# A hybrid attention/Hyena layer on 8 cores: filter without setup block, sine arguments shared between VectorE and ScalarE, loads around the sines' move, and the value split on another engine

## The chip, the cores and the metric

One Trainium2 chip, all 8 cores, each running the same program on its own 256 of the 2048 tokens. There is no exchange between the cores: what a core needs of the other tokens it computes itself. The metric is the device time in microseconds of the slowest core. Below, PE is TensorE, DVE is VectorE, ACT is ScalarE, POOL is GpSimd and SP is SyncE; SPq and ACTq are the DMA queues of SP and ACT.

## What is computed

One layer of a diffusion backbone: a token-mixing part of two branches, neighbourhood attention and a long convolution (Hyena), then a gated convolutional feed-forward. The change touches the making of the Hyena filter and the start of the attention:

```python
def hyena_filter(L, w1, b1, w2, b2, w3, b3, sin_freq, decay):
    ...
    h = jnp.sin(sin_freq[0] * (z @ w1 + b1))
    h = jnp.sin(sin_freq[1] * (h @ w2 + b2))
    h = (h @ w3 + b3).reshape(L, 2, D_HYENA)
    h = (h * jnp.exp(-t[:, None, None] * jnp.abs(decay)[None])).astype(jnp.float32)
    k_circ = jnp.concatenate([h[:, 0], jnp.zeros((1, D_HYENA), jnp.float32), h[:0:-1, 1]], axis=0)
    return k_circ / jnp.sum(jnp.abs(k_circ), axis=0, keepdims=True)
```

The arguments of the sines are large (the frequencies are scaled by 8), so the kernel first takes whole turns off them: the turns are counted by adding and subtracting a large constant (`magic`), and 2 pi, in three parts, is taken off that many times.

In the attention each matrix is split into a high and a low part (`x_hi` as the engine rounds it, `x_lo = x - x_hi`), and each product is three products of those parts.

## The kernel before

The program is a row of phases, each a block of one instruction stream per engine, with a barrier of all engines and a clearing of semaphores between them: `setup_phase`, `filter_phase`, `hyena_input_phase`, `hyena_phase`, `local_phase`, `attention_phase`, `merge_phase`, `up_phase`, `down_phase`. Within a phase each engine runs its stream in the order written, and waits on semaphores.

`setup_phase` (lines 139 to 151) loads three constants: `vec`, `corec` and `mean`.

`filter_phase` (line 154 on). SP loads z, the small weights w1, w2 and hid, and cond, all counted on one semaphore `z_in`, then four of the eight w_mod blocks (1 MB each), the constants of the tile loop, the other four w_mod as their buffers come free, the first 512 tokens (`load_tokens(0)`, 2 MB), the local windows (`load_local`, 8 of 544 KB, three buffers), the second tokens, and, once the sines no longer need the buffer `u`, the first eight weights of the next phase (512 KB each). PE runs the first filter layer on two halves of 1024 columns, then, for each half, a product for the modulation (`modulation(c)`, 16 matmuls) and the half's second layer. DVE makes each sine's argument in seven instructions (lines 510 to 516, a chain in which each waits for the one before): scale and shift out of PSUM, turn count, unshift, three parts of 2 pi, clamp. ACT takes the sine. The second layer's sines of one half of the partitions go straight to `sines`; the other half is moved there by a DMA on ACT's queue (line 416, the move).

Then comes the tile loop: 32 products (line 337, `tile(n)`; two to a tile of 128 lags). ACT makes the decay (line 432), DVE multiplies (line 541, `kc`), ACT takes the magnitude (line 438), POOL sums it (line 297). The first two tiles are stored to DRAM as they are (line 445), the others go through `ksel` (lines 546 and 552) with two buffers, stored by ACT's queue (line 448). The products wait for all four sines (`layer` at 4); the second product also for the move of the first half. After products 6 and 10 PE runs the other two modulations; after 28 it waits for the token squares summed by POOL (line 302) and takes their mean (line 374).

`attention_phase` (line 1558 on). ACT makes the high parts of kx, q, q_rot, the four chunks of k, and v (lines 1773 and 1775). DVE makes the low parts of all but v (line 1826). POOL clears buffers, adds the mask to the halo's bias (line 1646), then to the bias of one unit (head and half of the own tokens) after another (line 1653), and between units 1 and 2 makes the low part of v (line 1651). PE runs the scores of the two halo tokens as each chunk of k is split, then the units' scores. DVE's first logits are the halo's (line 1874).

## Time and profile before

| | us |
|---|---|
| median of 3 runs (lowest, highest) | 1077.47 (1072.65, 1077.61) |
| profiled execution, its own time | 1076.45 |
| its span on the slowest core, core 3 | 1074.7 |
| spans of the eight cores | 1052.9 to 1074.7 |
| filter, from the start to the next phase's first work on core 3 | 0 to 135.23 |
| attention, from its first work to the merge | 658.67 to about 785 |

All rows below are of core 3. A stage is read from its own stretch: what each engine is busy, what it waits for and which wait ends last. The granted clock of TensorE is given as a share: 1.00 is 2.4 GHz, 0.50 is 1.2 GHz.

### The profile page before, as it was taken

The page shows a single profiled execution, that of the slowest core. Times are in us where ns is not written, and L with a number is a line of the kernel's source. Part 1 is how long each engine was busy: PE and PEld are TensorE (multiplying, and loading weights), DVE is VectorE, ACT ScalarE, POOL GpSimd, SP SyncE. Part 2 cuts the span into 40 slices and gives each one's busy share as a digit, 9 for nine tenths or more (in the row PEclk, how much of TensorE's full clock was granted, in tenths as well). Part 3 has the DMA queues.
Part 4 walks back from the last instruction along what each step waited for, and adds up shares of the span by engine and source line. Part 5 has one row for each costly group of instructions (what it writes and reads, how often), then busy time and mean ns, then how long its engine had stood idle before and what let it go on. Part 6 is the DMA issues. An engine that isn't in the chain of part 4 may idle for free. (4 is left out here: it accounts for less than half of the span.)

```text
span 1074.7 us, 13071 instructions; the slowest of 8 cores (1052.9 to 1074.7 us)
## 1 busy us (share of the span) xinstructions
PE 910.7 (85%) x4950; PEld 725.8 (68%) x4950; DVE 712.3 (66%) x1000; ACT 401.8 (37%) x667; POOL 453.4 (42%) x236
## 2 busy tenths in 40 slices
PE   5698479999995899998697996699889499997995
PEld 1122248878883466666597985378769399997995
DVE  5759676878855889996685877567460659666003
ACT  0359453432311322210332104145324366665332
POOL 0058673213000157774123203423044279886782
PEclk9889679999996999999799997589989699999998
DMA  6935820200003423121937773012264145554451
GB/s 179 292 130 154 297 79 1 79 1 1 1 1 90 173 87 117 59 65 54 294 125 221 210 230 122 22 56 67 90 215 118 40 157 180 188 183 157 154 180 40
DMA packets 54663, 131.86 MB, mean 123 GB/s; under 512 B 6269, under 2 KB 12037, under 8 KB 54535
## 3 DMA queue, kind: packets, MB, share of 16 engines
q1 hardware_dynamic: 49591, 119.22, 35.2%
q10 hardware_dynamic: 5010, 11.81, 3.4%
q8 instruction: 39, 0.64, 0.2%
q14 instruction: 23, 0.19, 0.0%
HBM read 122.48 MB, written 5.77 MB: 119 GB/s over the span
## 5 line engine op out<-in xcount | busy, mean ns | idle before, releaser
L1208 POOL TENSOR_TENSOR ring_w_lo<-ring_w_raw,ring_w_hi 128x1024 fp32r<-128x1024 f32 x74 | 180.2, 2445 | 89.3 <-ACT ring_w_hi L1203 88.9
L134 PE MATMUL hyin_acc<-hyin_act_hi,hyin_w_hi 128*128 128x512 f32 x256 | 103.3, 404 | 7.3 <-DVE hyin_act_lo L758 6.3
L1203 ACT ACTIVATE ring_w_hi<-ring_w_raw 128x1024 fp32r<-128x1024 f32 x74 | 78.1, 1058 | 82.8 <-DMA ring_w_raw<-in_w_up 37.1
L134 PE MATMUL up_acc<-ffn_hi,ring_w_hi 128*128 128x258 f32 x352 | 101.3, 288 | 6.8 <-DVE ffn_lo L2190 5.3
L136 PE MATMUL hyin_acc<-hyin_act_hi,hyin_w_lo 128*128 128x512 f32 x256 | 100.9, 394 | 0.0
L135 PE MATMUL hyin_acc<-hyin_act_lo,hyin_w_hi 128*128 128x512 f32 x256 | 100.9, 394 | 0.0
L136 PE MATMUL up_acc<-ffn_hi,ring_w_lo 128*128 128x258 f32 x352 | 100.5, 286 | 0.0
L135 PE MATMUL up_acc<-ffn_lo,ring_w_hi 128*128 128x258 f32 x352 | 100.5, 286 | 0.0
L979 PE MATMUL hy_own<-hy_x_own,hy_w_own 128*128 128x260 f32 x320 | 74.6, 389 | 4.4 <-DMA hy_w_own<-in_w_in 4.4
L979 PEld LDWEIGHTS hy_own<-hy_x_own,hy_w_own 128*128 128x128 f32 x320 | 61.8, 194 | 21.3 <-issue 6.7
L297 POOL TENSOR_TENSOR filt_ksum<-filt_ksum,filt_kabs 128x512 f32<-128x512 f32 x32 | 44.1, 1379 | 69.4 <-ACT filt_kabs L438 67.8
L134 PEld LDWEIGHTS up_acc<-ffn_hi,ring_w_hi 128*128 128x128 f32 x352 | 67.9, 193 | 7.9 <-issue 6.0
L135 PEld LDWEIGHTS up_acc<-ffn_lo,ring_w_hi 128*128 128x128 f32 x352 | 68.1, 193 | 0.0
L136 PEld LDWEIGHTS up_acc<-ffn_hi,ring_w_lo 128*128 128x128 f32 x352 | 67.6, 192 | 0.0
L134 PEld LDWEIGHTS hyin_acc<-hyin_act_hi,hyin_w_hi 128*128 128x128 f32 x256 | 48.8, 191 | 22.5 <-DVE hyin_act_lo L758 9.0
L638 POOL TENSOR_TENSOR hyin_xsum<-hyin_xsum,hyin_sq 128x512 f32<-128x512 f32 x21 | 27.1, 1292 | 82.1 <-ACT hyin_sq L711 80.6
L1208 POOL TENSOR_TENSOR loc_w_lo<-loc_w_raw,loc_w_hi 128x1024 fp32r<-128x1024 f32 x12 | 29.8, 2490 | 65.2 <-ACT loc_w_hi L1203 65.2
L1511 DVE SCALAR_TENSOR_TENSOR loc_wm_and_sum<-loc_wm_and_sum,cond 128x512 f32<-128x512 f32 x56 | 47.1, 840 | 14.7 <-DMA loc_wm_and_sum<-in_w_mod 10.4
L134 PE MATMUL down_acc<-hid_hi,ring_w_hi 128*128 128x256 f32 x176 | 50.9, 289 | 6.0 <-PEq L122 6.0
L135 PEld LDWEIGHTS hyin_acc<-hyin_act_lo,hyin_w_hi 128*128 128x128 f32 x256 | 48.8, 191 | 10.4 <-issue 0.7
L136 PEld LDWEIGHTS hyin_acc<-hyin_act_hi,hyin_w_lo 128*128 128x128 f32 x256 | 48.8, 190 | 10.4
L1121 DVE TENSOR_TENSOR hy_prod<-hy_spec_u,hy_spec_k 128x1024 f32<-128x1024 f32 x28 | 53.4, 1963 | 0.8
(389 smaller groups left out, 2486.5 us busy)
## 6 DMA issues: line engine op xcount, KB each, us to landing
ring_w_raw<-in_w_up SPq DMA_DIRECT2D x44, 512.0 KB, 3.2
loc_wm_and_sum<-in_w_mod SPq DMA_DIRECT2D x64, 256.0 KB, 4.1
ring_w_raw<-in_w_down SPq DMA_DIRECT2D x22, 512.0 KB, 3.4
hy_w_own<-in_w_in SPq DMA_DIRECT2D x20, 512.0 KB, 4.0
filt_wm<-in_w_mod SPq DMA_DIRECT2D x8, 1024.0 KB, 11.0
hy_kc<-scratch_kc SPq DMA_DIRECT2D x9, 512.0 KB, 5.5
att_bias<-in_rpb SPq DMA_DIRECT2D x16, 288.0 KB, 2.7
x_group<-in_x SPq DMA_DIRECT2D x4, 1024.0 KB, 13.7
```

Source lines behind the costliest of these rows:

```text
L134: nc.tensor.matmul(out, w_hi, x_hi, start=first, stop=False)
L135: nc.tensor.matmul(out, w_hi, x_lo, start=False, stop=False)
L136: return nc.tensor.matmul(out, w_lo, x_hi, start=False, stop=last)
L297: nc.gpsimd.tensor_tensor(ksum[:, :], ksum[:, :], kabs[:, n % KABS, :], ALU.add).then_inc(ksum_done, 1)
L638: nc.gpsimd.tensor_tensor(xsum[:, :], xsum[:, :], sq[:, k % 2, :], ALU.add).then_inc(x_used, 1)
L979: last = nc.tensor.matmul(own[:, j % QB, 0:NQ], w_own[:, j % WQ, k, :], x_own[:, k, :], start=(k == 0), stop=(k == KD - 1))
L1121: tt(prod[:, i % 2, n, :], flat(us[:, a, :]), flat(ks[:, b, :]), ALU.mult).then_inc(prods, 1)
L1203: self.nc.scalar.activation(self.hi[:, slot, :, :], self.raw[:, slot, :, :] if there is None else there, ACT.Copy).then_inc(self.hi_done, 1)
L1208: self.nc.gpsimd.tensor_tensor(self.lo[:, slot, :, :], self.raw[:, slot, :, :] if there is None else there, self.hi[:, slot, :, :].bitcast ...
L1511: nc.vector.scalar_tensor_tensor(out, wm[:, n % WM, :], core.cond[:, kk, 0:1], out, ALU.mult, ALU.add).then_inc(mod_step, 1)
```

## The change

It has four parts.

1. `setup_phase` is gone. `vec`, `corec` and `mean`, and also `hid` and `cond`, are loaded in `filter_phase` on ACT's queue, each group with its own semaphore. z comes in two halves, w1 between them; the first layer waits for its half of z and for w1, the second for w2.
2. Two of the seven instructions that make a sine's argument go to ACT: the scale and shift out of PSUM (`take`, with the shift multiplied through beforehand) and the unshift of the turn count (`unshift`). DVE keeps the turn count, the three parts of 2 pi and the clamp, interleaved between the halves. PE runs both halves of the second layer between modulation 0 and modulation 1.
3. The first tokens and two of the eight weights are loaded ahead of the last four w_mod. The local windows, the other six weights and the second tokens are loaded after the sines' move (before: windows and second tokens without regard to it, all weights after it and behind the windows).
4. In the attention the low part of v is made by DVE behind k's chunks. POOL waits for it ahead of its first add.

```diff
-def setup_phase(nc, core):
...
-                sp.dma_start(core.vec[:, :], d["vec"]).then_inc(const_in, 16)
-                sp.dma_start(core.corec[:, :], d["corec"]).then_inc(const_in, 16)
-                sp.dma_start(core.mean[:, :], d["mean"]).then_inc(const_in, 16)
...
         @block.sync
         def _(sp):
-            sp.dma_start(z[:, :], d["z"]).then_inc(z_in, 16)
-            sp.wait_ge(zeroed, 2)
+            for c in range(2):
+                sp.dma_start(z[:, ds(quarter * c, quarter)], d["z"][:, ds(quarter * c, quarter)]).then_inc(z_in[c], 16)
+                if c == 0:
+                    sp.wait_ge(zeroed, 1)
+                    for h in range(2):
+                        sp.dma_start(w1[FEATS * h:FEATS * h + FEATS, ds(64 * h, 64)], d["filt_w1"]).then_inc(w1_in, 16)
             for h in range(2):
-                sp.dma_start(w1[FEATS * h:FEATS * h + FEATS, ds(64 * h, 64)], d["filt_w1"]).then_inc(z_in, 16)
-                sp.dma_start(w2[64 * h:64 * h + 64, ds(64 * h, 64)], d["filt_w2"]).then_inc(z_in, 16)
-                sp.dma_start(hid[64 * h:64 * h + 64, :], d["filt_hid"]).then_inc(z_in, 16)
-            sp.dma_start(cond[:, :, :], d["cond"]).then_inc(z_in, 16)
+                sp.dma_start(w2[64 * h:64 * h + 64, ds(64 * h, 64)], d["filt_w2"]).then_inc(w2_in, 16)
...
+            load_tokens(0, x_in)
+            load_weights(range(2))
             for n in range(WM, 2 * GROUPS):
                 load_mod(n)
-            load_tokens(0)
-            for k in range(KD):
-                load_local(k)
-
-            for h in range(2):
-                sp.wait_ge(x_in[h], 16)
-            load_tokens(1)
             sp.wait_ge(layer, 4)
             for c in range(2):
                 sp.wait_ge(moved[c], 16)
-            for c in range(FIRST):
-                sp.dma_start(core.first_weights(c), d["w_in"][U0 + c]).then_inc(next_x, 16)
+            for k in range(XL):
+                load_local(k)
+            load_weights(range(2, FIRST))
+            load_tokens(1, [next_x, next_x])
+            for k in range(XL, KD):
+                load_local(k)
...
-            pe.wait_ge(z_in, 16 * N_Z)
-            filter_layer(0, 0)
-            filter_layer(0, 1)
+            pe.wait_ge(w1_in, 32)
+            for c in range(2):
+                pe.wait_ge(z_in[c], 16)
+                filter_layer(0, c)
             pe.wait_ge(silu, 1)
+            modulation(0)
+            pe.wait_ge(w2_in, 32)
             for c in range(2):
-                modulation(c)
                 pe.wait_ge(layer, c + 1)
                 filter_layer(1, c)
+            modulation(1)
...
+            def take(n, c):
+                at = ds(quarter * c, quarter)
+                act.wait_ge(mm_layer, 2 * n + c + 1)
+                nc.scalar.activation(h2[:, at], ps_h[:, at], ACT.Identity, bias=shift[:, n:n + 1], scale=hid[:, 2 * n + 1:2 * n + 2]).then_inc(argument, 1)
+
+            def unshift(n, c):
+                at = ds(quarter * c, quarter)
+                act.wait_ge(rounded, 2 * n + c + 1)
+                nc.scalar.activation(turns[:, at], turns[:, at], ACT.Identity, bias=shift[:, 2:3]).then_inc(whole, 1)
...
-            sine(0, 0)
+            for c in range(2):
+                take(0, c)
+            for c in range(2):
+                unshift(0, c)
+            for c in range(2):
+                sine(0, c)
             modulation(0)
-            sine(0, 1)
-            modulation(1)
+            for c in range(2):
+                take(1, c)
+                unshift(1, c)
             act.wait_ge(const_in, 16 * N_CONST)
             nc.scalar.activation(decay[:, :, :], decay[:, :, :], ACT.Abs).then_inc(ready, 1)
             sine(1, 0)
             sine(1, 1)
+            modulation(1)
...
+            for c in range(2):
+                turn_count(0, c)
+            for c in range(2):
+                reduce(0, c)
+                clamp(0, c)
+            turn_count(1, 0)
+            reduce(1, 0, (two_pi_1, two_pi_2))
+            turn_count(1, 1)
+            reduce(1, 0, (two_pi_3,))
+            clamp(1, 0)
+            reduce(1, 1)
+            clamp(1, 1)
...
             pool.wait_ge(const_in, 16 * 5)
+            pool.wait_ge(v_split, 2)
             nc.gpsimd.tensor_tensor(bias_h[:, CTX:], bias_h[:, CTX:], mask_h[:, :], ALU.add).then_inc(halo_bias, 1)
             for u in range(UNITS):
-                if u == 2:
-                    for at, t in value_parts:
-                        pool.wait_ge(split_v, 1)
-                        nc.gpsimd.tensor_tensor(v_lo[at, t, :], v_raw[at, t, :], v_hi[at, t, :].bitcast(F32), ALU.subtract).then_inc(v_split, 1)
...
             for n in range(K_SPLIT, len(parts)):
                 split_low(n)
+            for at, t in value_parts:
+                dve.wait_ge(split_v, 1)
+                nc.vector.tensor_tensor(v_lo[at, t, :], v_raw[at, t, :], v_hi[at, t, :].bitcast(F32), ALU.subtract).then_inc(v_split, 1)
```

## Rows read from the trace of the kernel before

**Rows 1.** Busy time by stage: PE, PEld, DVE, ACT, POOL, clock, DMA share, GB/s

```profile
0.00:135.23 135.23, 91.83 (x224) 27.81 (x224) 95.12 (x112) 67.31 (x97) 55.68 (x49) 0.87 0.68 209
658.67:785.00 126.33, 99.83 (x583) 78.39 (x584) 78.12 (x152) 50.75 (x94) 39.91 (x29) 0.81 0.24 75
```

**Rows 2.** Timeline of the start: start, duration, engine, line, what, [idle before, releaser]

```profile
0.74 0.40 SPq L147 DMA_DIRECT2D vec<-in_vec  x1
5.61 0.37 SPq L231 DMA_DIRECT2D filt_z<-in_z  x1
10.15 0.57 SPq L237 DMA_DIRECT2D filt_cond<-in_cond  x1
12.48 7.19 PE L324 MATMUL filt_ps_h<-filt_z,filt_w 66*128 66x512 f32 x8 [12.48 <-DMA filt_cond<-in_cond]
```

**Rows 3.** Tile view of `u` (arguments and sines): ns min/median/max, first and last start

```profile
L510 DVE TENSOR_SCALAR u<-filt_ps_h,filt_hid x4: 1344/1344/1344, 16.3 to 40.9; 128x1024 f32<-128x1024 f32 x4
L511 DVE TENSOR_SCALAR u<-u x4: 695/696/696, 17.7 to 42.3; 128x1024 f32<-128x1024 f32 x4
...
L513 DVE SCALAR_TENSOR_TENSOR u<-u x4: 1224/1225/1226, 19.1 to 43.7; 128x1024 f32<-128x1024 f32 x4
...
L410 ACT ACTIVATE u<-u x2: 1057/1058/1059, 23.6 to 31.0; 128x1024 f32<-128x1024 f32 x2
```

**Rows 4.** ACT's groups by form: busy us, mean ns, idle before

```profile
L727 ACT ACTIVATE u<-hyin_acc,const,vec 128x512 f32<-128x512 f32 x16 | 12.4, 773 | 0.0
```

**Rows 5.** Timeline of the filter, w_mod's first loads to the tile loop

```profile
10.77 4.33 SPq L243 DMA_DIRECT2D filt_wm<-in_w_mod  x4
...
20.19 9.42 PE L313 MATMUL filt_ps_s<-filt_wm,cond 128*2 128x512 f32 x16 [0.51 <-DMA filt_wm<-in_w_mod]
...
41.44 0.55 ACTq L416 DMA_DIRECT2D filt_sines<-u  x1
...
50.41 2.07 PE L337 MATMUL filt_ps_h<-filt_w,filt_sines 128*128 128x512 f32 x2 [9.63 <-ACT filt_sines L414]
...
53.23 7.06 PE L337 MATMUL filt_ps_h<-filt_w,filt_sines 128*128 128x512 f32 x9 [0.75 <-DMA filt_sines<-u]
```

**Rows 6.** Busy time in two stretches of the tile loop, columns as in rows 1

```profile
75.00:80.00 5.00, 4.85 (x13) 1.00 (x11) 2.73 (x3) 1.83 (x5) 3.04 (x2) 1.00 0.07 28
...
115.00:120.00 5.00, 2.58 (x9) 2.21 (x10) 4.93 (x6) 2.56 (x4) 4.64 (x4) 0.50 1.04 326
```

**Rows 7.** Tile loop: DVE's waits for stores, PE around them, a store's landing

```profile
61.51 7.03 PE L313 MATMUL filt_ps_s<-filt_wm,cond 128*2 128x512 f32 x16
...
63.03 1.31 DVE L541 TENSOR_TENSOR filt_kc<-filt_ps_h,filt_dec 128x512 f32<-128x512 f32 x2 [3.58 <-DMA scratch_kc<-filt_kc]
...
117.42 1.84 PE L374 MATMUL filt_ps_m<-mean,filt_xsum 128*128 128x1 f32 x8 [5.61 <-POOL filt_xsum L302]
...
DVE filt_ksel L546 <- DMA scratch_kc<-filt_ksel: 6.0, 2, 3.3
...
DMA to landing us min/median/max: 2.0/3.3/8.9
```

**Rows 8.** Timeline of the attention's start

```profile
662.08 1.23 DVE L1826 TENSOR_TENSOR q_rot_lo<-q_rot,att_qr_hi 128x1040 fp32r<-128x1040 f32 x1
...
664.27 18.05 DVE L1826 TENSOR_TENSOR kv_lo<-kv,att_k_hi 128x832 fp32r<-128x832 f32 x4
...
664.73 4.12 ACT L1775 ACTIVATE att_v_hi<-kv 128x4096 fp32r<-128x4096 f32 x2
...
670.61 10.82 POOL L1651 TENSOR_TENSOR kv_lo<-kv,att_v_hi 128x4096 fp32r<-128x4096 f32 x2
...
665.44 0.37 PE L1612 MATMUL att_s_ps<-att_kx_hi,att_qh_hi 128*16 128x256 f32 x1 [7.93 <-DVE kv_lo L1826]
...
667.77 0.55 PE L1614 MATMUL att_s_ps<-att_k_hi,att_qh_lo 128*16 128x416 f32 x1
...
685.19 0.41 DVE L1874 CUSTOM_DVE_ANT_0 att_e_h<-att_s_ps,att_bias_h 16x256 f32<-16x256 f32 x1 [2.87 <-PE att_s_ps L1614]
```

More of the change, by code:

```diff
@@ L274, in _ @@
                 sp.wait_ge(x_in[h], 16)
[L275 to L283 removed]
+            sp.wait_ge(next_w, 16 * FIRST)
+            sp.wait_ge(next_x, 32)
         @block.gpsimd
@@ L357, in _ @@
             pe.wait_ge(ready, 3)
+            pe.wait_ge(set_in, 48)
             for n in range(2 * N_T):
@@ L401, in modulation @@
                 nc.scalar.activation(mod_row[:, ds(BANK * g, BANK)], ps_s[0:2, g % 2, :], ACT.Copy).then_inc(mod_out, 1)
-            act.wait_ge(z_in, 16 * N_Z)
-            nc.scalar.activation(core.cond[:, :, :], cond[:, :, :], ACT.Silu).then_inc(silu, 1)
+            for h in range(2):
+                act.dma_start(hid[64 * h:64 * h + 64, :], d["filt_hid"]).then_inc(hid_in, 16)
+            act.dma_start(cond[:, :, :], d["cond"]).then_inc(cond_in, 16)
+            for tile, name in ((core.vec, "vec"), (core.corec, "corec"), (core.mean, "mean")):
+                act.dma_start(tile[:, :], d[name]).then_inc(set_in, 16)
+            act.wait_ge(cond_in, 16)
+            nc.scalar.activation(core.cond[:, :, :], cond[:, :, :], ACT.Silu).then_inc(silu, 1)
+            def take(n, c):
[6 more added lines that the diff above has]
+                nc.scalar.activation(turns[:, at], turns[:, at], ACT.Identity, bias=shift[:, 2:3]).then_inc(whole, 1)
             def sine(n, c):
-                act.wait_ge(wrap, CHAIN * (2 * n + c + 1))
+                act.wait_ge(clamped, 2 * n + c + 1)
                 at = ds(quarter * c, quarter)
@@ L487, in _ @@
             per_chunk = lambda name: vec[:, VEC[name]:VEC[name] + 2 * KH]
-            dve.memset(w3[FILTER_HIDDEN:, :], 0.0).then_inc(zeroed, 1)
+            dve.memset(w3[FILTER_HIDDEN:, :], 0.0).then_inc(w3_zeroed, 1)
+            dve.memset(shift[:, 2:3], -magic).then_inc(shifted, 1)
+            dve.wait_ge(hid_in, 32)
+            for n in range(2):
+                tt(shift[:, n:n + 1], hid[:, 2 * n:2 * n + 1], hid[:, 2 * n + 1:2 * n + 2], ALU.mult).then_inc(shifted, 1)
+            dve.wait_ge(set_in, 48)
             tt(const[:, 0, :], per_chunk("hy_w0"), per_chunk("hy_w1"), ALU.add).then_inc(consts, 1)
@@ L500, in _, with turn_count, reduce, clamp @@
             dve.memset(sines[FILTER_HIDDEN:, :, :], 1.0).then_inc(ready, 1)
[L502 to L516 removed]
+            def turn_count(n, c):
+                at = ds(quarter * c, quarter)
+                dve.wait_ge(argument, 2 * n + c + 1)
+                if n:
+                    dve.wait_ge(layer, c + 1)
+                nc.vector.tensor_scalar(turns[:, at], h2[:, at], float(1 / (2 * np.pi)), magic, ALU.mult, ALU.add).then_inc(rounded, 1)
+            def reduce(n, c, parts=(two_pi_1, two_pi_2, two_pi_3)):
+                at = ds(quarter * c, quarter)
+                dve.wait_ge(whole, 2 * n + c + 1)
+                for part in parts:
+                    chain(nc.vector.scalar_tensor_tensor(h2[:, at], turns[:, at], -part, h2[:, at], ALU.mult, ALU.add))
+            def clamp(n, c):
+                at = ds(quarter * c, quarter)
+                nc.vector.tensor_scalar(turns[:, at], h2[:, at], pi_below, -pi_below, ALU.min, ALU.max).then_inc(clamped, 1)
+            for c in range(2):
+                turn_count(0, c)
+            for c in range(2):
+                reduce(0, c)
[7 more added lines that the diff above has]
+            clamp(1, 1)
             for t in range(N_T):
```

52 lines of the change are left out of this document (16 added, 36 removed).

## Prediction

> **What bounds the kernel now.** Read the spans of the cores first: the slowest of the eight, core 3, sets the time, and its trace is used throughout. Then the busy time by stage. The stages follow each other behind barriers of all engines, so what a stage loses or gains goes into the total. The change touches two of them: the filter, from the start to 135.23 us, and the attention, from 658.67 us [rows 1]. No engine is full in the first (PE 92, DVE 95, ACT 67, POOL 56 of 135 us): it is a chain of waits, and the timeline shows it in three parts.
>
> First, the start. Constants go out at 0.74 us, but z, the first thing the filter needs, only at 5.61 us, behind the setup block and its barrier; PE then waits until 12.48 us, and what releases it is cond, the last of eight transfers counted by one semaphore and issued at 10.15 us [rows 2]. The first filter layer does not read cond. Second, the sines: four passes (two layers, two column halves), each of seven DVE instructions of 1024 elements: 1.34 us from PSUM, three of 0.70, three of 1.23 [rows 3], together 7.1 and with gaps 7.35 us. They follow one another almost without a break from 16.3 us to 48.2 us, the second layer's columns also waiting for a modulation of 9.4 us on PE. Third, the tile loop (32 products with DVE, ACT and POOL behind): its first product starts at 50.41 us, the second waits until 53.23 us for the move of the sines, which was issued at 41.44 us [rows 5] and so took 11.7 us beside a DMA that was full. Later DVE waits twice for its own stores, at the time when the last tokens and the weights are loaded at 326 GB/s [rows 6, 7].
>
> In the attention, DVE splits k_lo in four instructions of 128x832 that take 18.05 us together [rows 8], while the same operation on 1040 elements took 1.23 us just before. What runs beside the slow ones is POOL, with three adds and its own split of v_lo, until 681.4 us.
>
> **The change, step by step, on core 3's times.**
>
> *Start.* z's first half is issued where vec was, at 0.74 us; w1 follows the clearing of w1 and w2 on POOL (about 1.1 us) with two issues of 0.3 and 0.6 us. Cond's issue at 10.15 us released PE 2.3 us later; the same lag behind w1's second issue at about 1.5 us gives 3.8 us. Bounds are 3.8 and 7.6 us (only the 4.87 us of the setup block gained); I take 4.5 us, near the first, since a w1 transfer is of 8 KB as cond's. The six issues put on ACT's queue (hid twice, cond, vec, corec, mean) cost ACT some 3 us, before it has anything else to do; hid lands by about 4 us, ahead of its use. DVE's constants and its clearing of `sines` now wait for vec, end near 11.6 us, and `turn_count` of the first pass queues behind them; it is not needed before 13 us.
>
> *Sines.* Two of seven instructions leave DVE (the scaling out of PSUM and the unshift), so a pass costs it 0.70 + 3 x 1.23 + 0.69 + gaps = 5.3 us. ACT gets them. No row shows `take` (PSUM, 1024 elements, scale and bias); 512 elements so cost 0.77 us [rows 4] and 1024 from SBUF 1.06 us [rows 3]: bounds 1.06 and 1.55, taken 1.25. `unshift` is 1.1 us. No table load comes in: Sin, Copy and Abs already run without one, and Identity runs later behind another table. Followed through the queues:
> PE's first layer is done at 8.3 and 11.9 us (3.8 and 7.2 us after its start, as now). ACT: take 0 to 9.5, take 1 to 13.15, unshift 0 to 14.3, unshift 1 to 15.4. DVE: the reduction of half 0 to 18.9, of half 1 to 23.4; ACT's sines end at 19.95 and 24.45 us. PE meanwhile runs modulation 0: its first weights were issued at 10.77 and there at 20.19 us [rows 5]; issued at 3.6 us they are there at 13, and it ends at 22.4. Layer two then takes 2.0 us a half: 24.4 and 26.5 us; modulation 1 stands behind both now and not between them. ACT copies modulation 0 (0.6), then take 26.3, unshift 28.2, take 29.45; DVE finishes half 0 at 33.4 and half 1 at 37.9 us; ACT's last sine (two parts, 2.1 us) ends at 40.1 us. So `layer` 4 comes at 40.1 instead of 50.4 us.
>
> *Move.* It is issued near 34.8 us. The DMA is still full then: 0.5 MB of z, 4.2 of w_mod, 0.9 of constants, 2.1 of tokens and 1.0 of weights, and four more w_mod of 1 MB that wait for PE; at some 300 GB/s this lasts until about 46 us. So I give the move 10 us: the second product starts at 45 instead of 53.2 us. With the two measured landings, 7.4 and 11.7 us, it is 42.2 to 46.5; with PE starting two us later 48.5. **Front: 8.2 us (4.7 to 11).**
>
> *Loop, early part.* SP now releases, once both moves have landed, three local loads, six weights and the second tokens, 6.7 MB; before, only three locals ran here and the DMA then lay almost idle, at 28 GB/s from 75 to 80 us [rows 6]. kc's third tile waits for the stores of the first: now until 63.03 us, idle 3.58 [rows 7]. A store takes 3.3 us in the median and 8.9 at most, the latter when weights and tokens run beside it. With 9 us, the third tile is free at 56.5, that is 11.5 us after the loop's second product against 9.8 now; the difference is taken up by the modulation of 7.03 us on PE which comes at this point in both [rows 7]. Taken: 0, bound: 13 us lost (rivals). The locals 3 to 7 run as now, behind PE's squares.
>
> *Loop, late part.* Tokens and weights are gone, and with them DVE's two waits of 6.0 us in sum [rows 7]. Not all is won: PE's mean square, and the last three products behind it, wait for POOL's sum until 117.42 us [rows 7], whose pace the stores do not set. Bounds 0 and 6; taken 2, a third. SP's loads, which now land at the phase's end, are in long before.
>
> The DMA does not become the bound: 209 GB/s over 135 us are 28.3 MB [rows 1], at 326 GB/s [rows 6] 87 us.
>
> The Trainium skill (DMA: Bandwidth & Descriptors, "Queues, rings and completion order") says that each DMA engine takes turns between the queues that have work, packet by packet. By that rule the moves and stores, on ACT's queue, pay for a busy SP queue but not for its length; the stores at 8.9 us at most agree with it, the move's 11.7 us for 256 KB only in part; if it holds, the first rival below does not come about and the sum stays as it is.
>
> *Attention.* v_lo goes from POOL to DVE, behind k_lo, and POOL's adds wait for it. With POOL at rest the four k_lo take 0.98 us each (1.23 us for 1040 elements): 664.3 to 668.2. v_hi is there at 668.85 [rows 8]; v_lo is then 4096 + 512 elements at 1.18 ns, 5.4 us, done at 674.3. POOL's add of the halo bias (832 elements at the 2.35 ns of its v_lo) ends at 676.3. PE's halo scores are nine matmuls a chunk, the first at 665.44 and the ninth ending at 668.32 at the lower clock [rows 8], 2.9 us; four chunks without the waits between them are 11.6 us, so 677.0. The later of the two is what DVE's first logits wait for: 677.0 instead of 685.19. v_lo itself was needed only by the halo's values at 692.9. **8.2 us**; 6 if v_lo and the add run a quarter slower, 9.7 if PE's clock rises on the way. POOL's adds for units 0 and 1 (576 elements, 1.4 us each) end at 677.7 and 679.1, before their logits. All behind it shifts by the same.
>
> **Sum.** 8.2 + 0 + 2 + 8.2 = 18.4 us. The profiled execution took 1076.45 us (span 1074.7), so 1058.0. It stands 1.0 us under the median of the three runs, 1077.47, whose lowest is 1072.65; I leave that as it is: **1058 us**.
>
> **Rivals.**
> *The stores queue behind SP's released loads.* If a transfer on ACT's queue ends only when SP's 6.7 MB before it have gone, kc's third tile waits until some 22 us after the release, near 70 instead of 56.5: 13.5 us lost, and the move lands 2 us later. 1058 + 15 = 1073 us. For it: the move's 11.7 us; against it: no store over 8.9 us beside the same depth of loads. From 14 us of extra wait on, it takes the whole result within 0.5%.
> *The clock falls in the attention.* The stage ran at a granted 0.81 [rows 1], so partly at the lower level of 1.2 GHz (0.5). Shorter waits move where PE is idle. If PE came to the units without the rise and stayed at 1.2 GHz, its 99.8 us would become 99.8 x 0.81/0.5 = 162: 1058 + 62 = 1120 us. It turns the result slower from 24 us on, that is a stage clock under 0.65. Against it: PE's work gets denser there, not sparser.
> *Only one of the two stages pays.* The move's landing bounds the front (4.7 us) with the late part at 0: 1076.45 - 4.7 - 8.2 = 1063.5; within the forecast's range.
> *More than forecast.* The front at 11, the late part at 6, the attention at 9.7: 1049.7 us.
>
> **Chances and range.** Forecast with its bounds, 1050 to 1067: 0.75; stores behind loads, 1067 to 1076: 0.12; better than 1050: 0.08; slower by the clock or by something not seen: 0.05. The range 1048 to 1069 leaves out about 0.2. What measurement can tell here from no change is about 0.5%, 5.4 us: faster than 1072.1 has 0.88, within 0.07, slower 0.05.
>
> **What would show it.** First product of layer one near 4.5 us; the first Exp table load, now at 50.4 us, near 40; the second product of the loop at 42 to 47; kc's third tile at 54 to 59 (at 70, the rival); no wait of DVE for a store behind 100 us; hyin's start near 125 instead of 135.2 us. In the attention, k_lo four times about 1 us and the first halo logits 12.7 us after the first k_lo starts instead of 20.9. The prediction fails if a wait of more than 13 us comes up at the loop's begin, or if the stage clock of the attention falls.

## The result, and the profile after

| | before | after |
|---|---|---|
| median, us | 1075.06 | 1062.03 |
| ratio, with its 95% interval | | 0.9875 [0.9837, 0.9912] |
| slowest core's span in the profiled execution, us | 1074.7 (core 3) | 1055.7 (core 6) |
| next phase starts, mean of the eight cores | 131.6 | 127.7 |
| attention, first work to merge, mean of the cores | 113.3 | 101.6 |

13.0 us were gained of 18.4 that the sum had, and 1062 lies inside the range. The phases between the two stages took 521 and 522 us, so the gain is theirs. The slowest core is another one after the change, so means over the eight cores are compared; rows are of core 6. Kernels with the same filter agree to 0.5 us in the mean start of the next phase (131.6 and 131.1 with the old one, 127.6 to 127.9 in three kernels with the new one). The runs e9 to e12 below were executed on a chip whose cores 0 to 3 had a granted clock of 0.87 to 0.88 in every execution, the kernel before too, so they are compared with each other and with its 1097.68 us there, without an interval.

Busy time by stage, for [rows 1] and, in two stretches of the loop, for [rows 6]: stretch, PE, PEld, DVE, ACT, POOL, clock, DMA share, GB/s.

```profile
0.00:130.37 130.37, 91.70 (x224) 27.42 (x224) 85.05 (x107) 76.27 (x105) 56.12 (x48) 0.88 0.72 217
651.89:756.30 104.41, 84.36 (x528) 66.47 (x528) 65.64 (x143) 48.87 (x91) 26.92 (x26) 0.85 0.21 63
75.00:80.00 5.00, 4.85 (x15) 1.75 (x13) 3.65 (x5) 3.86 (x6) 1.42 (x1) 1.00 1.01 360
115.00:120.00 5.00, 3.96 (x11) 2.88 (x12) 2.21 (x3) 0.78 (x2) 4.71 (x4) 0.50 0.14 52
```

DVE has 10 us less to do in the filter and ACT 9 more. The full DMA has moved from the loop's end to its start. The second line is to be compared with the attention of the kernel before up to its merge. On core 3 the merge starts at 773.12 us: the stretch in [rows 1], to 785, runs 12 us into it. From the first work to the merge it reads:

```profile
658.67:773.12 114.45, 87.99 (x528) 68.03 (x528) 74.83 (x141) 48.84 (x91) 39.81 (x28) 0.79 0.18 57
```

So DVE's work fell by 9 us and POOL's by 13, with the same 528 matmuls, and the clock rose from 0.79 to 0.85.

The filter's timeline, for [rows 2, 5, 7]:

```profile
2.00 0.60 ACTq L402 DMA_DIRECT2D filt_cond<-in_cond  x1
3.59 0.45 ACTq L404 DMA_DIRECT2D mean<-in_mean  x1
5.75 7.70 PE L316 MATMUL filt_ps_h<-filt_z,filt_w 66*128 66x512 f32 x8 [5.75 <-DMA filt_w<-in_filt_w]
11.91 0.17 DVE L515 TENSOR_TENSOR const<-vec 128x8 f32<-128x8 f32 x1 [6.13 <-DMA mean<-in_mean]
...
13.81 3.47 DVE L526 MEMSET filt_sines<- 64x4096 f32 x1 [0.89 <-issue]
17.31 1.30 DVE L534 TENSOR_SCALAR u<-u 128x1024 f32<-128x1024 f32 x2
...
16.34 8.97 PE L305 MATMUL filt_ps_s<-filt_wm,cond 128*2 128x512 f32 x16 [2.89 <-DMA filt_wm<-in_w_mod]
...
39.12 0.51 ACTq L428 DMA_DIRECT2D filt_sines<-u  x1
...
49.03 8.07 PE L329 MATMUL filt_ps_h<-filt_w,filt_sines 128*128 128x512 f32 x12 [2.61 <-DMA filt_sines<-u]
...
59.08 1.29 DVE L582 TENSOR_TENSOR filt_kc<-filt_ps_h,filt_dec 128x512 f32<-128x512 f32 x2 [3.83 <-DMA scratch_kc<-filt_kc]
...
116.04 1.84 PE L371 MATMUL filt_ps_m<-mean,filt_xsum 128*128 128x1 f32 x8 [5.99 <-POOL filt_xsum L294]
```

PE starts at 5.75 us. But `mean`, issued at 3.59, lands at 11.9, and DVE's seven constants and its 3.5 us of clearing stand ahead of the first turn count, which so comes at 17.31 us (16.0 on the mean of the cores). The first w_mod lands late too: modulation 0 starts at 16.34 us (16.0 on the mean). The move, issued at 39.12 us, holds the second product until 49.03. The pieces of the sines, in the tile view of `u` for [rows 3] (ns), and the landing of a store to compare with [rows 7]:

```profile
L540 DVE SCALAR_TENSOR_TENSOR u<-u x12: 1217/1224/1225, 19.2 to 40.2; 128x1024 f32<-128x1024 f32 x12
...
L411 ACT ACTIVATE u<-filt_ps_h,filt_shift,filt_hid x4: 1182/1196/1204, 9.7 to 32.5; 128x1024 f32<-128x1024 f32 x4
...
L416 ACT ACTIVATE u<-u,filt_shift x4: 1134/1150/1150, 18.0 to 35.9; 128x1024 f32<-128x1024 f32 x4
```

```profile
DMA to landing us min/median/max: 2.0/4.0/11.3
```

The attention's start, for [rows 8]:

```profile
657.47 3.83 DVE L1864 TENSOR_TENSOR kv_lo<-kv,att_k_hi 128x832 fp32r<-128x832 f32 x4
662.09 5.02 DVE L1881 TENSOR_TENSOR kv_lo<-kv,att_v_hi 128x4096 fp32r<-128x4096 f32 x2 [0.79 <-ACT att_v_hi L1813]
...
667.26 1.92 POOL L1688 TENSOR_TENSOR att_bias_h<-att_bias_h,att_mask_h 16x832 f32<-16x832 f32 x1 [12.98 <-DVE kv_lo L1881]
...
669.22 0.41 DVE L1915 CUSTOM_DVE_ANT_0 att_e_h<-att_s_ps,att_bias_h 16x256 f32<-16x256 f32 x1 [2.11 <-POOL att_bias_h L1688]
...
660.98 0.55 PE L1655 MATMUL att_s_ps<-att_k_hi,att_qh_lo 128*16 128x416 f32 x1
...
662.17 0.35 PE L1654 MATMUL att_s_ps<-kv_lo,att_qh_hi 128*16 128x416 f32 x1
```

k_lo takes 0.96 us a piece, v_lo 5.02 us; in the halo's scores a matmul of the same shape falls from 0.55 to 0.35 us, where the granted clock rises from 0.50 to 1.00 beside an almost unbroken run of matmuls (stretch and columns as in rows 1):

```profile
658.00:662.00 4.00, 3.36 (x13) 1.76 (x14) 3.30 (x4) 4.00 (x3) 0.00 (x0) 0.50 0.05 20
662.00:667.00 5.00, 4.27 (x25) 2.17 (x23) 4.91 (x2) 1.34 (x2) 0.00 (x0) 1.00 0.00 0
```

The stage begins at 651.89 us, so the first halo logits come 17.3 us after it, on every core (before: 27.7 on the mean, 26.5 on core 3).

### The profile page after: what moved, and what is told of

It reads as the page before. It is cut to its first block and busy times, and to the rows that moved or that the text cites. A ratio compares the mean times of both kernels' runs of the same rounds, so it can differ in the third digit from the quotient of the medians.

```text
span 1055.7 us, 13054 instructions; the slowest of 8 cores (1038.8 to 1055.7 us)
## 1 busy us (share of the span) xinstructions
PE 911.3 (86%) x4950; PEld 728.6 (69%) x4950; DVE 699.4 (66%) x997; ACT 411.0 (39%) x675; POOL 441.1 (42%) x234
## 5 line engine op out<-in xcount | busy, mean ns | idle before, releaser
L1552 DVE SCALAR_TENSOR_TENSOR loc_wm_and_sum<-loc_wm_and_sum,cond 128x512 f32<-128x512 f32 x56 | 49.7, 888 | 13.3 <-DMA loc_wm_and_sum<-in_w_mod 8.9
L135 PEld LDWEIGHTS hyin_acc<-hyin_act_lo,hyin_w_hi 128*128 128x128 f32 x256 | 48.9, 191 | 10.4 <-issue 0.7
L136 PEld LDWEIGHTS hyin_acc<-hyin_act_hi,hyin_w_lo 128*128 128x128 f32 x256 | 48.8, 191 | 10.4
L134 PE MATMUL down_acc<-hid_hi,ring_w_hi 128*128 128x256 f32 x176 | 51.1, 291 | 4.8 <-PEq L122 4.8
## 6 DMA issues: line engine op xcount, KB each, us to landing
filt_wm<-in_w_mod SPq DMA_DIRECT2D x8, 1024.0 KB, 18.4
x_group<-in_x SPq DMA_DIRECT2D x4, 1024.0 KB, 18.3
```

The lines of the kernel that those rows point to most:

```text
L134: nc.tensor.matmul(out, w_hi, x_hi, start=first, stop=False)
L135: nc.tensor.matmul(out, w_hi, x_lo, start=False, stop=False)
L136: return nc.tensor.matmul(out, w_lo, x_hi, start=False, stop=last)
L1552: nc.vector.scalar_tensor_tensor(out, wm[:, n % WM, :], core.cond[:, kk, 0:1], out, ALU.mult, ALU.add).then_inc(mod_step, 1)
```

## Experiments: the two stages apart

**e1**, the kernel before with the fourth part alone; **e2**, the changed kernel without it:

```diff
 e1   for n in range(K_SPLIT, len(parts)):
          split_low(n)
+     for at, t in value_parts:              # DVE, taken from POOL
+         dve.wait_ge(split_v, 1)
+         nc.vector.tensor_tensor(v_lo[at, t, :], ...)
+     pool.wait_ge(v_split, 2)               # ahead of POOL's first add
```

> The kernel before with the fourth part alone: the low part of v on DVE, POOL's adds behind it. My theory: the two stages of the change do not touch each other, and the attention gives what its stage shows over all cores, 113.3 to 101.6 us, so 11.7 us less than before (1063.5), with the first halo logits 17.3 us after the first work of the stage. Rival: the stage gives the 8.2 us of the prediction, and the rest of those 11.7 us came with the filter's change, through another state of PE's clock or of the cores' relative start: 1067 us and a stage of about 105 us.

> The changed kernel with its fourth part undone: the filter's three parts alone. My theory: the next phase starts 4.0 us earlier on the mean of the cores (131.6 to 127.7), and 2 to 5 us are gained in all: 1070 to 1073. Rival: the filter gives the 10.2 us that the prediction set down for front and late part (1065), and part of it is lost in the changed kernel by what follows.

e1: 0.9906 [0.9879, 0.9933], 10.1 us of 1075.89. The first halo logits come at 17.3 us, the stage is 103.8 us on the mean. That lies between the two expectations, 101.6 us with 11.7 gained and about 105 with 8.2. All kernels with the held adds together decide it: in the eleven that have the fourth part as it is (the changed kernel, e1, e3 to e9, e11 and e12, each with another filter), the stage's mean is 101.6 to 104.1 us (103.0 over all), and without that part 113.3 (before) and 112.7 (e2). So the fourth part is worth about 10 us, the 101.6 of the profiled execution was the low end of a spread, and nothing in it points to the filter. e2: 0.9962 [0.9940, 0.9984], 4.1 us, next phase at 127.9 us, as expected. The two add to 14.2 against 13.4 together (1.25% of 1075), equal within their intervals: no effect of one stage on the other is seen, and the filter's shortfall is the filter's own.

## Experiments: the filter's front

**e3** undoes the sharing of the arguments (all seven instructions on DVE again; its lines are not shown), **e4** takes DVE's constants and its clearing out of the way:

```diff
 e4   dve.memset(shift[:, 2:3], -magic).then_inc(shifted, 1)
+     dve.memset(sines[FILTER_HIDDEN:, :, :], 1.0).then_inc(ready, 1)
...
-     dve.wait_ge(set_in, 48); seven constants; dve.memset(sines ...)
...
          reduce(0, c)
          clamp(0, c)
+     dve.wait_ge(set_in, 48); seven constants
```

> The changed kernel with its second part undone: DVE makes a sine's argument in seven instructions again, ACT only the sines; loads, waits and PE's order as changed. My theory: DVE starts its first pass at 17.3 us, when its constants are through, and four passes of 7.35 us end at 46.7 instead of 42.1 us; the last sine is then 4 to 5 us later than in the changed kernel, the first half's move is issued 1 to 1.5 us later, and the second product comes 1.5 to 2.5 us later: the sharing is worth about 2 us in all. Rival: the start of the loop is bound by the transfers, whatever the sines do; the second product stays at 47.5 us and the time at that of the changed kernel.

> The changed kernel with DVE's clearing of sines put at its very start and the wait for vec, corec and mean, with the seven small constants, put behind the first layer's clamps. My theory: the first turn count is done 6 us earlier (near 11 instead of 17.3 us), the first reduction 3.3 us earlier (15.9 instead of 19.2), but the second layer of half 0 stays at 25.6 us, behind modulation 0 on PE; so the last sine comes only 1.5 to 2 us earlier and the total gains 0 to 1.5 us. Rival: the wait for the constants is all that the front lost against the prediction: last sine 3.3 us earlier (38.8 on the mean), the second product 2 to 3 us earlier, and the total 2 to 3 us shorter than the changed kernel.

e3: the last sine starts at 46.4 instead of 42.1 us, as expected, but no product then waits for the move: the second product comes at 49.3 instead of 47.5 us, DVE's second multiplication of the loop 1.5 us later (51.1 against 49.6), and the next phase 0.8 us later (128.5). Ratio 0.9894 [0.9862, 0.9926]. The 4.3 us of the sharing are mostly turned into a wait for the move; what is left is too small for these intervals.

e4, core 6:

```profile
10.51 0.69 DVE L522 TENSOR_SCALAR u<-u 128x1024 f32<-128x1024 f32 x1 [3.82 <-ACT u L411]
...
25.43 3.68 PE L316 MATMUL filt_ps_h<-u,filt_w 128*128 128x512 f32 x8 [0.30 <-PE filt_ps_s L305]
```

The first turn count is 6.8 us earlier (5.2 on the mean), the second layer hardly: it stands behind modulation 0 on PE. Last sine 1.5 us earlier, second multiplication 1.4, next phase 1.2; the time is that of the changed kernel (0.9879 [0.9846, 0.9912]). So the wait for the constants explains 1.4 us of the 2.5 by which the second product (47.5 on the mean, 46.1 here) came later than forecast.

The rest has a second cause, which e11 (below; it has this edit too) lets one read. In e4 modulation 0 starts at 15.4 us on the mean, where the forecast had 13. In e11 the first w_mod lands early by itself, and modulation 0 starts at 13.3; then the second layer starts at 22.6, the last sine ends at 40.2 and the second product starts at 44.1 us; the forecast had 22.4, 40.1 and 45. On its core 6:

```profile
13.71 3.57 PE L305 MATMUL filt_ps_s<-filt_wm,cond 128*2 128x512 f32 x4 [0.99 <-DMA filt_wm<-in_w_mod]
...
39.16 1.06 ACT L426 ACTIVATE filt_sines<-u 64x1024 f32<-64x1024 f32 x1
```

Why that first load takes 9.2 to 12.1 us from its issue, on the mean of one run or another with the new start (8.3 in the kernel before), no run shows.

**e8** has e4's edit and also splits modulation 0 around the halves of the second layer (not shown: DVE works the second layer half by half, and ACT copies modulation 0 behind the `take`s):

```diff
-    modulation(0)
     for c in range(2):
+        modulation(0, (c,))
         pe.wait_ge(layer, c + 1)
         filter_layer(1, c)
```

> The run with the constants behind, and beside that PE's first modulation in two halves, one ahead of each half of the second filter layer, and DVE's second layer half by half. My theory: once the constants are out of the way, the second layer waits for modulation 0 on PE, so layer two of half 0 starts at 22 to 23 instead of 25.4 us, the last sine starts 2 to 3 us earlier than with the constants behind (34 us on the mean for the first move, 38 for the last sine's start), and the second product is 1 to 2.5 us earlier than its 46.0 us there; the total gains 1 to 2 us on the changed kernel. Rival: the start of the loop is bound by the transfers: the move takes as much longer as it starts earlier, the second product stays at 46 us, and the total stays.

A miss of the edit: on ACT's queue half 0's second sine stood behind half 1's `take` and `unshift`, which were now later, so the first move was issued at 37.8 us and took 10.8, and the second product came at 48.7 instead of 46.1. Next phase 129.3; 0.9861 [0.9830, 0.9893], no different from e4. It does not tell the two theories apart.

**e7** takes 3 MB of tokens and weights out of the move's way, **e9** the last two modulation weights too:

```diff
-    load_tokens(0, x_in)
-    load_weights(range(2))
-    for n in range(WM, 2 * GROUPS):
+    for n in range(WM, WM + 2):              # e7: 2 * GROUPS
         load_mod(n)
     sp.wait_ge(layer, 4)
     for c in range(2):
         sp.wait_ge(moved[c], 16)
+    for n in range(WM + 2, 2 * GROUPS):      # e9 alone
+        load_mod(n)
     for k in range(XL):
         load_local(k)
-    load_weights(range(2, FIRST))
+    load_tokens(0, x_in)
+    load_weights(range(FIRST))
```

> The changed kernel with the first tokens and the first two weights also loaded behind the sines' move, so that only modulation weights run beside it. My theory: the move's 8 to 10 us are those of a full DMA; with 3 MB less in the queue it lands in 3 to 5 us, so before the first product (43.2 us) or within 1 us of it, and the second product starts at 44 to 45 instead of 47.5 us; the stores of the first tiles then wait beside 3 MB more, so that the gain is given back, and the total stays within 2 us. Rival: the move's time is its own (two transfers of 256 KB between partitions), whatever runs beside it: it still takes 8 us or more and the second product stays at 47 us.

> The run of the quiet move, with the last two modulation weights held back behind the move as well; beside the quiet move the DMA had still been 0.8 busy. Two theories on the move's 8 to 10 us. It shares the DMA with the loads: with nothing of SP's in flight from some 37 us on, it lands 2 to 5 us after its issue, so the second product follows the first without a wait for DMA, at 43 to 45 us. It is slow by itself: 8 us or more again, second product at 46 to 48 us with a DMA that is nearly idle between 38 and 45 us. Either way 2 MB more run beside the first stores and the time is that of the quiet move or up to 3 us more.

e7: the 3 to 5 us of the theory did not come. The move took 8.6 to 9.4 us on seven cores and 4.1 on core 3, with a DMA that was 0.70 to 0.94 busy beside it; the second move took 5.6 instead of 8.4, and the second product came at 46.9 instead of 47.5. The next phase came at 130.2 instead of 127.7, ratio 0.9895 [0.9867, 0.9924]. e9 settles it. Its DMA in the stretch from 32 to 50 us (issues, KB each, median us to landing), and DVE on core 6:

```profile
filt_sines<-u ACTq DMA_DIRECT2D x2, 256.0 KB, 2.9
```

```profile
44.45 0.69 DVE L583 TENSOR_TENSOR filt_kc<-filt_ps_h,filt_dec 128x512 f32<-128x512 f32 x1 [0.23 <-PE filt_ps_h L330]
...
54.99 1.29 DVE L583 TENSOR_TENSOR filt_kc<-filt_ps_h,filt_dec 128x512 f32<-128x512 f32 x2 [8.13 <-DMA scratch_kc<-filt_kc]
```

In a DMA with nothing else to do the move lands in 2.9 us (9.5 on the mean in the changed kernel, beside a full DMA) and the second multiplication comes at 46.4 instead of 49.6. All of it is lost again at the first stores, beside 5 MB more: the wait at the third tile is 7.7 to 10.6 us on the cores (3.8 to 5.8 in the changed kernel), the next phase comes at 133.6 us. The time is 1093.43 us, against 1085.02 with the changed kernel's filter (e10).

## Experiments: the loads behind the move

**e5** puts weights and second tokens behind all windows, as they were; **e6** spreads them:

```diff
 e5  for k in range(XL): load_local(k)
+    for k in range(XL, KD): load_local(k)
     load_weights(range(2, FIRST))
     load_tokens(1, [next_x, next_x])
-    for k in range(XL, KD): load_local(k)
 e6  for k in range(XL): load_local(k)
-    load_weights(range(2, FIRST))
     load_tokens(1, [next_x, next_x])
     for k in range(XL, KD):
         load_local(k)
+        load_weights(range(k - 1, k))        # two behind the last
```

> The changed kernel with six weights and the second tokens loaded behind all eight local windows, as before the change, instead of behind the first three. My theory: these loads moved the stores' waits from the loop's end to its start and cost there about what they gave. So DVE's waits for stores at 70 to 84 us (3 to 5 and 2 to 3.5 us on each core) go, waits of the same kind come back behind 100 us (1.5 to 3.5 us, twice), the mean square is 2 to 4 us earlier than the 113.3 us of the changed kernel, the next phase starts within 1.5 us of its 127.7, and the time stays within 2 us of the changed kernel. Rival: a net loss of the early loads of 3 us or more, since the loop's start is on the path and its end is not: the next phase starts at 124 to 125 us and the time is 3 us less.

> The changed kernel with the second tokens behind the first three local windows and one weight (the last time two) behind each of the five others, so that the loads follow the pace of PE's squares. My theory: what stretches the stores is the depth of loads beside them; with 2 MB instead of 5 MB released at once, the second and third wait of DVE for a store (together 6 to 8 us) fall to 3 us or less, no wait of over 2 us comes back behind 100 us, and the next phase starts 2 to 4 us earlier than in the changed kernel. Rival: the loop's pace is set by PE's modulations and POOL's sums from 60 us on, so that the waits only fill time that is idle anyway: mean square and start of the next phase within 1 us of the changed kernel.

DVE's waits for its stores, us in sum, mean of the cores:

| | at the third tile | 65 to 90 us | from 90 us on |
|---|---|---|---|
| before | 4.6 | 0 | 5.3 |
| after | 4.8 | 6.2 | 0 |
| e5 | 3.8 | 0 | 4.7 |
| e6 | 4.5 | 2.8 | 4.7 |
| e9 | 9.3 | 7.4 | 0.9 |
| e11 | 4.6 | 2.8 | 3.1 |
| e12 | 6.2 | 0.7 | 2.6 |

Two such lines on core 6 of e5, and one of e6:

```profile
108.41 0.66 DVE L585 TENSOR_SCALAR filt_ksel<-filt_kc,corec 128x512 f32<-128x512 f32 x1 [3.42 <-DMA scratch_kc<-filt_ksel]
119.20 0.49 DVE L585 TENSOR_SCALAR filt_ksel<-filt_kc,corec 128x512 f32<-128x512 f32 x1 [2.70 <-DMA scratch_kc<-filt_ksel]
```

```profile
72.28 0.49 DVE L587 TENSOR_SCALAR filt_ksel<-filt_kc,corec 128x512 f32<-128x512 f32 x1 [3.29 <-DMA scratch_kc<-filt_ksel]
```

e5: the early waits go, the late ones come back, the mean square is 1.5 us earlier (111.8; 2 to 4 were expected), the next phase 0.6 later (128.2), the ratio 0.9883 [0.9856, 0.9911]. The theory holds: moving these loads was worth nothing by itself. But 6.2 us of waits gone gave only 1.5 at the mean square, so most of such a wait is not on the path. e6: the early waits fall to less than half, as expected, but waits come back behind 90 us, which was not; they all stand ahead of the mean square. Mean square 111.6, next phase 125.7, 2.0 us less than in the changed kernel, the low end of what was expected; the ratio, 0.9860 [0.9826, 0.9895], is within the intervals of the others.

What counts at the end is a wait behind the mean square. In the kernel before it stood on core 3 here:

```profile
125.17 0.49 DVE L546 TENSOR_SCALAR filt_ksel<-filt_kc,corec 128x512 f32<-128x512 f32 x1 [3.27 <-DMA scratch_kc<-filt_ksel]
```

Such a wait is 2.1 to 2.4 us on the mean in the kernel before, e1 and e5, and the next phase starts 16.4 to 16.9 us after the mean square; in the changed kernel and e6 there is none, and it starts 14.3 and 14.1 us after it.

**e11** joins e4 and e6. **e12** also puts modulation 2 behind modulation 1, its weights ahead of the first tokens, and modulation 3 behind product 6.

> The two edits that helped the filter, together: constants behind and loads spread. My theory: the one gains at the front (1.2 us at the next phase's start), the other in the loop (2 us), and they add: next phase at 124 to 125 us on the mean of the cores instead of 127.7, ratio to the kernel before 0.983 to 0.986. Rival: an earlier start of the loop only meets the same transfers: 125.7 us and the ratio of the spread alone, 0.986.

> The same, and beside it modulation 2 right behind modulation 1, in the 6.2 us in which PE waits for the second layer's sines, its two weights loaded ahead of the first tokens; modulation 3 behind product 6 in place of it. My theory: from 48 to 75 us the loop is bound by PE (25 of 27 us busy on core 6 of the changed kernel, 14 of them the two modulations), so 7.0 us of its work moved into idle time give 3 to 5 us: the mean square comes at 106 to 109 us on the mean, the next phase at 120 to 122, ratio 0.979 to 0.983. Rival: DVE's waits for the stores set the pace there and modulations only fill them: the waits grow by as much, mean square and next phase as in the run with constants and spread.

e10 (below) has the changed kernel's filter: next phase 127.6 us, time 1085.02. e11: 122.3 us and 1080.57, ratio 0.9844. So its next phase comes 5.3 us earlier, where the sum of the two was 3.2, and the time is 4.4 us lower. Up to 1.5 us of the 5.3 are an earlier landing of the first w_mod (modulation 0 starts at 13.3 instead of 14.8 us), which neither edit touches; without it the two edits add, or do a little better. e12: PE's 7 us in the gap gave nothing. The mean square came at 111.8 against 108.1 (expected 106 to 109), the next phase at 126.1 against 122.3 (expected 120 to 122), and the time was 1081.67. The first product came later (44.5 against 40.2): 1.5 us of that since the last sine was later, behind a first w_mod that landed 2 us later, and 2.9 behind modulation 2. DVE's wait at the third tile grew by 1.6 us, and modulation 3 itself waited 0.5 to 10 us for its weights. Neither theory's numbers came, the rival's (as e11) no more than mine. What set the pace, the stores or those weights, stays open.

## Experiment: POOL beside DVE

**e10**, the changed kernel without one line:

```diff
-    pool.wait_ge(v_split, 2)
     nc.gpsimd.tensor_tensor(bias_h[:, CTX:], bias_h[:, CTX:], mask_h[:, :], ALU.add)
```

> The changed kernel without POOL's wait for the low part of v: the value split stays on DVE, POOL's adds run as early as before the change. My theory: DVE and POOL hold each other up when both run operations of two inputs (before the change a cast of 8 elements on DVE took 1.94 us, just as long as POOL's add beside it); so POOL's first three adds, 1.94 and 2.79 us, now stand beside DVE's casts and k_lo, these end 3 to 4.7 us later, and the first halo logits come 18 to 19.5 us after the stage's first work instead of 17.3. Rival: what made k_lo slow was the v split on POOL alone, and the wait is needless: k_lo starts and ends as in the changed kernel, the halo's bias is ready early, and the first logits come when PE's scores and v_lo are done, 15 to 16 us after the stage's first work; 1 to 2 us are gained.

Core 6, stage from 655.42 us:

```profile
660.73 4.65 DVE L1874 CAST att_qh_hi<-att_qr_hi 64x8 fp32r<-64x8 f32 x1
...
665.49 3.83 DVE L1863 TENSOR_TENSOR kv_lo<-kv,att_k_hi 128x832 fp32r<-128x832 f32 x4
...
675.41 0.41 DVE L1914 CUSTOM_DVE_ANT_0 att_e_h<-att_s_ps,att_bias_h 16x256 f32<-16x256 f32 x1 [1.16 <-PE att_s_ps L1655]
...
660.65 1.97 POOL L1687 TENSOR_TENSOR att_bias_h<-att_bias_h,att_mask_h 16x832 f32<-16x832 f32 x1 [2.83 <-DMA att_pick_side<-in_pick_side]
662.59 2.76 POOL L1690 TENSOR_TENSOR att_bias<-att_bias,att_mask 128x576 f32<-128x576 f32 x2
```

DVE's cast of 64x8 elements takes 4.65 us, as long as POOL's adds beside it (4.73), and then k_lo runs at its own 3.83 us. So it is on five cores; on cores 2, 3 and 7 the adds met k_lo itself, which took 8.1 to 8.2 us. The first logits come at 19.5 us on the mean: the theory, and not the rival. The same explains the kernel before. Beside k_lo on core 3 stood, ahead of the 10.82 us of POOL's v_lo in [rows 8]:

```profile
664.34 2.77 POOL L1646 TENSOR_TENSOR att_bias_h<-att_bias_h,att_mask_h 16x832 f32<-16x832 f32 x1 [3.28 <-DMA att_pick_side<-in_pick_side]
...
667.09 3.55 POOL L1653 TENSOR_TENSOR att_bias<-att_bias,att_mask 128x576 f32<-128x576 f32 x2
```

DVE's four pieces took 1.03, 4.17, 11.00 and 2.09 us, and the three long ones each ended 0.9 us after an instruction of POOL had ended (668.49, 679.42 and 681.43 us). The 18.05 us are some 3.7 of DVE's own and 14.4 of POOL's.

Yet the stage took 101.8 us, against 102.5 in e11 on the same chip: the 2.2 us did not reach its end. The clock offers a reason. Its third ten us of the stage on core 6, first in e11, then in e10:

```profile
670.45:680.45 10.00, 8.95 (x35) 5.06 (x34) 3.63 (x11) 2.91 (x9) 2.84 (x3) 0.50 0.21 59
```

```profile
675.42:685.42 10.00, 6.81 (x34) 4.25 (x35) 5.26 (x19) 3.74 (x9) 2.68 (x2) 0.68 0.21 59
```

With the adds held, PE makes the halo's scores early, has little to do while DVE and POOL catch up (1.2 us busy from 15 to 20 us of the stage on core 6 of e11), and then runs the first units' scores at the lower level (0.50 to 0.54 on cores 4 to 7, 0.66 to 0.68 in e10). The stretch that goes with the stage's length is the one from 40 to 50 us, here on cores 6 and 5 of e11, whose stages took 105.9 and 101.5 us:

```profile
690.45:700.45 10.00, 9.42 (x51) 8.31 (x50) 7.35 (x18) 5.46 (x14) 3.85 (x3) 0.66 0.26 73
```

```profile
683.09:693.09 10.00, 8.90 (x68) 7.79 (x68) 8.07 (x21) 5.73 (x13) 3.33 (x3) 1.00 0.30 83
```

Over the 88 stages of the eleven kernels with the held adds (eight cores each), a granted clock of 0.66 to 0.67 in this stretch goes with 103.7 to 106.0 us, one of 0.83 with 102.9 to 103.6, and one of 1.00 with 99.7 to 103.0. No edit changed the clock alone, so that it is the cause of the lost 2.2 us is argued and not shown.

## Why the prediction was right, and where it was not

The time fell inside the range and the way it was forecast, and the mechanisms of the start, the move, the loop's late part and the attention were as described. The terms were not all of their size, and part of the agreement is luck, as the sum at the end shows.

*Start: nearly right.* PE's first layer came at 5.5 us on the mean, not 4.5; gained 6.9 us of 8.0. (The forecast has this layer done at 11.9 us; by its own 4.5 and 7.2 that is 11.7, which changes nothing behind it.)

*Sines: two waits ahead of them were mis-sized.* The pieces were right (`take` 1.20 against 1.25, `unshift` 1.15 against 1.1). One step that failed is "DVE's constants and its clearing of `sines` ... end near 11.6 us": they ended near the first turn count at 16.0 on the mean (17.3 on core 6), since the landing of `mean` took 7.1 us (8.3) and the clearing 3.5. The other is the first w_mod, "issued at 3.6 us they are there at 13": modulation 0 started at 16.0 on the mean, and the second layer stands behind it (25.6 against 22.4). The last sine starts 6.5 us earlier, not 10. Without the constants it is 8.0 (e4); with the weights there at 13.1 as well (e11) the forecast's 40.1 us is met.

*Move: right in size.* Forecast 10 us, measured 9.5 on the mean. That it is the price of the full DMA is now shown (e9). The runs also show that such a transfer pays for a busy SP queue but does not wait for its end: 256 KB took three times as long beside it, the second move and the stores landed in 2.0 to 11.3 us, and the first rival, in which they wait until 6.7 MB are through, did not come about. The Trainium skill (DMA: Bandwidth & Descriptors, "Queues, rings and completion order") says that each DMA engine takes turns, packet by packet, between the queues it has work for. The landings agree with that; the turns themselves no run shows.

*Reference core.* Core 3 was the laggard of the kernel before (next phase 135.2, mean 131.6). Its second multiplication came 1.6 us behind the mean (55.34 against 53.75), and so the front had been given 1.6 us that could not be counted on: in e1, which has the same filter, core 3 is not behind but 0.8 us ahead of the mean. With the 2.5 us of the late sines this accounts for the front: 8.2 forecast, 4.1 measured at the loop's second multiplication (53.75 to 49.64).

*Loop, early part: taken at 0, cost 2.7.* 4.1 us ahead at the second multiplication had become 1.4 at the mean square. The step was "the difference is taken up by the modulation": it covers the third tile, whose wait is as before, but two or three more waits for stores stand at 70 to 84 us, 6.2 us in sum, which the prediction did not have. e5, without these waits, loses 0.8 us on the same way, so the released loads account for 1.9 of the 2.7; where the 0.8 go stays open.

*Loop, late part: right.* 1.4 us ahead at the mean square, 4.0 at the next phase: 2.6 against 2. The wait for a store behind the mean square is gone, as the comparison of e5 with e6 shows.

*Attention: mechanism right, size low.* 10.4 us at the first logits on the mean, 10.1 in time (e1) against 8.2. On core 3 itself it was 9.2, inside the bounds. The step was PE's halo scores at the lower clock until 677.0, 18.3 us after the stage's start: the clock rose on the way, which was the upper bound, and they ended 14.4 us after it. What the first logits then waited for was the other term, POOL's add of the halo's bias: forecast for 676.3, 17.6 us after the start, measured at 17.3.

*The clock's rival did not come about.* Its price was also wrong: it took PE's 99.8 us from the stretch that runs into the merge. With the stage's own 88.0 us and 0.79 the time at the lower level alone would be 139 us, 51 more and not 62. Over the stage the clock rose on the mean from 0.82 to 0.88. Only in its third ten us did it fall (0.70 to 0.53), and over the eleven kernels the stage gained about 10 us, as much as its first logits did.

*Sum.* The mean core gained 4.0 + about 10, where 10.2 + 8.2 was forecast: the filter's terms two and a half times too large, the attention's a fifth too small, and the total 5 us too large. That 1062 lies inside the range is in part luck: the range was 21 us wide, and the attention's 2 us too few hid a part of the filter's 6 too many.

*Signs.* As named: the third tile at 57.9 us, no wait for a store behind 100 us, k_lo at 0.96 us a piece. Missed: the second product at 47.5 (42 to 47), the first Exp table load at 44.8 on core 6 (near 40), the next phase at 127.7 (near 125). The first halo logits came 11.7 us after the first k_lo, a little better than 12.7.

## What to carry to other kernels

Take a sum's times from the mean of the cores or say how far the chosen one is from it: part of the slowest core's excess is chance of one execution, and an edit cannot be counted on to bring it. Before moving loads out of one wait, list every small transfer that will then run beside them; spreading the loads over the loop gave the earliest start of the next phase (125.7 us, against 127.7 moved early and 128.2 moved late), though the times of the three are not told apart. A wait that goes is worth only what is left of it on the path: here 6.2 us of waits were worth 1.5. An engine's instruction that is much slower than the same one a few rows above points to the neighbour that runs at that time.

## What was not expected of the hardware

Some instructions of DVE all but stop beside POOL's additions: a cast of 64x8 elements took 4.65 us beside 4.73 us of adds, and 0.16 otherwise. It does not hold for all of them. In the loop of the kernel before, beside POOL's sums, the multiplication that reads PSUM (kc, line 541) keeps its 0.7 us, while the one of ksel that reads SBUF alone (line 552) takes 1.6 instead of 0.75. Core 3:

```profile
117.49 3.18 POOL L297 TENSOR_TENSOR filt_ksum<-filt_ksum,filt_kabs 128x512 f32<-128x512 f32 x2 [0.21 <-ACT filt_kabs L438]
117.90 1.64 DVE L552 SCALAR_TENSOR_TENSOR filt_ksel<-filt_kc,corec,filt_ksel 128x512 f32<-128x512 f32 x1
...
119.46 0.68 DVE L541 TENSOR_TENSOR filt_kc<-filt_ps_h,filt_dec 128x512 f32<-128x512 f32 x1
...
125.69 0.75 DVE L552 SCALAR_TENSOR_TENSOR filt_ksel<-filt_kc,corec,filt_ksel 128x512 f32<-128x512 f32 x1
```

So it is on all eight cores: the 69 of line 552 that stood wholly beside such a sum took 1.63 to 1.86 us, the 16 that met none 0.73 to 0.75, and those of line 541 took 0.67 to 0.69 either way.

And small loads at the head of ACT's queue took long while large ones ran on SP's: 8 KB of cond 7.4 us and 64 KB of `mean` 8.3 us on core 6 (7.0 and 7.1 on the mean). The same 64 KB took 3.4 us in the kernel before, and 256 KB in a DMA with nothing else to do 2.9. That the large loads are the reason is likely, but no run takes them away from these two.
